# The normalised rows of a mixture-of-experts stage stored in natural order, with the permutation taken by TensorE's weight loads

## Chip, cores and metric

One core of a Trainium2 chip runs the whole program in one launch. The metric is device microseconds of that core, the median of three runs. TensorE is called PE, its loads of the stationary operand PEld, VectorE DVE, ScalarE ACT, GpSimd POOL, and the engine that issues most of the loads SP.

## The reference

A decoder layer over 512 tokens of width 1024, in float32: a mixer sublayer with a residual, then a routed mixture of experts (MoE) with a residual, then a last norm. The change is at the seam between the two.

```python
h = rmsnorm(x, norm2_g[l])                      # 512 x 1024
grp_prob = softmax(t @ w_grp + b_grp)           # 4 groups, the best one is taken
exp_logits = t @ w_exp + b_exp                  # 16 experts, 4 to a group, the best two of the group
...
for e in range(N_EXPERTS):                      # 16
    hid = silu(t @ w1[e]) * (t @ w3[e])         # 1024 -> 512
    out = out + gate[:, e:e + 1] * (hid @ w2[e])
```

## The kernel before

The engines' programs are written out by hand, one function for each engine, with semaphores between them; nothing is scheduled by a tool. Tokens are in four tiles of 128 (TT = 4), the width in eight blocks of 128 (KD = 8).

**Matmuls in three parts.** Every large float32 product is made of three passes in a reduced float32 form (fp32r): a tensor is split into a high part, copied by ACT, and a low part, subtracted by DVE, and `three` (L1257) multiplies high by high, high by low and low by high. Weights come in chunks of 1 MB into six raw slots, and are split into four slots `w_hi`, `w_lo` (ACT L496, DVE L820).

**A permuted contraction.** The MoE weights w1 and w3, and the router weights, are read as `(p k) n -> p k n` with k = 8 (L100, L101): partition p of block k holds row 8p + k of the matrix. So the activations that meet them must stand with feature 8p + k on partition p of block k. Before the change this permutation is made where the normalised row is written. In the loop over token tiles behind the last projection of the mixer (`w_o1`), DVE adds the residual (L1049), takes the root's reciprocal (L1053), and writes `h2_nat[t]` (L1054): it reads the row with a step of eight elements, as it does the norm's weights, and writes eight contiguous blocks of 128.

**Who reads h2_nat.** (1) PE turns it, block by block: `turn_h2` (L1287) makes eight transposes for each tile, with a block of `h2_nat` as stationary operand and the identity moving; ACT copies the result out (L684), and `route` (L1298) multiplies it by the router weights. PE's order is written out: tile 0 and 1 of `w_o1`, `turn_h2(0)`, tile 2, `route(0)`, `turn_h2(1)`, tile 3, `route(1)`, `turn_h2(2)`, `turn_h2(3)`, `route(2)`, `route(3)`. (2) ACT and DVE split it into `rows_hi`, `rows_lo` (L689, L1039), which `gather` (L1403) uses as stationary operands against one-hot matrices: that collects the tokens of the experts 0 and 1, 64 matmuls of 256 columns. (3) POOL scatters its rows to `spread_rows` in DRAM with indirect DMAs (L439), once the routing is known (`pos_known`, L1151). For the experts from 2 on POOL loads a block of 128 rows from there (L447) into `block_rows`, and `turn_block` (L1416) makes eight transposes of it on PE.

**The expert loop.** Expert 0 and 1 run from the gather. PE's `body` (L1482) is then: transposes of the hidden values of the expert before (L1429, four), w1 of this expert, `turn_block` for the next (eight transposes), w3, and w2 of the expert before: 72 matmuls of 512 columns and 12 transposes for each expert. There are 14 calls of `turn_block`. Some overflow experts run only when an expert has more than 128 tokens.

Of the kernel before, what the change touches and what calls it, by code (L numbers as in the profile page):

```python
# [25 lines left out]
P = 128  # L26
SEQ, D = 512, 1024
TT = SEQ // P
KD = D // P
# [16 lines left out]
MUL, ADD, SUB = ALU.mult, ALU.add, ALU.subtract  # L46
# [41 lines left out]
def trunk(nc, x, norm1_g, w_in, conv_a_w, w_a_out, conv_b_w, conv_b_b, lru_wa, lru_ba, lru_wx,  # L88
# [21 lines left out]
    with ExitStack() as ctx:  # L110
        def sb(name, shape, dt=F32):
            return ctx.enter_context(nc.sbuf_tensor(name, shape, dt))

        def sem(name):
            return ctx.enter_context(nc.semaphore(name))
# [18 lines left out]
        ident = sb("ident", [P, P])  # L134
# [4 lines left out]
        stat = sb("stat", [P, 8, TT])  # L139
# [18 lines left out]
        m_rows = m[:, :].rearrange("p (t d) -> p t d", d=D)  # L158
        mt = m[:, :].rearrange("p (k s) -> p k s", s=SEQ)
        flat = {n: t[:, :, :].rearrange("p a b -> p (a b)") for n, t in (("ta", ta), ("tb", tb), ("tc", tc), ("td", td))}  # L160
        norm2_row, final_row = flat["tb"][:, 0:D], flat["tb"][:, D:2 * D]
        h2_nat = [flat["td"][:, 0:D], flat["td"][:, D:2 * D], flat["ta"][:, D:2 * D], flat["ta"][:, 0:D]]
        block_rows = [flat["td"][:, 0:D], flat["td"][:, D:2 * D]]
# [12 lines left out]
        one_hot = h_hi[:, 4:4 + TT, 2 * P:4 * P]  # L176
# [3 lines left out]
        rows_hi = y_hi[:, :, :].rearrange("p (t a) s -> p t (a s)", t=TT)  # L180
        rows_lo = y_lo[:, :, :].rearrange("p (t a) s -> p t (a s)", t=TT)
# [7 lines left out]
        def s(name):  # L189

            if name not in named:
                named[name] = sem(name)
            return named[name]
# [10 lines left out]
        def dve_reads(j):  # L204
            return sum(reader[k] in ("dve", "both") for k, _, _ in JOBS[:j + 1])
# [27 lines left out]
        def block_bank(h):  # L233
            return ps[:, 4 + 2 * h:6 + 2 * h, :].rearrange("p a (k s) -> p (a k) s", s=P)

        def block_of(tokens, h):
            return tokens[:, :, h * P:(h + 1) * P]

        def gate_of(g):

            return tb if g == 5 else sg

        def bank(j, q):
            return 4 * (j % 2) + q

        def col(name, i):
            r = ROWS[name] + i
            return cols[:, r:r + 1]
# [559 lines left out]
        def _(dve):  # L808
            made = [0]
            steps = [0]  # L810
            V = nc.vector

            def link(ins):

                steps[0] += 1
                ins.then_inc(s("dve_step"), 1)
                dve.wait_ge(s("dve_step"), steps[0])
# [47 lines left out]
            for k in range(KD):  # L865
                if k == 4 or k == 6:
# [3 lines left out]
                                       in1=h_hi[:, k, :], op0=MUL, op1=SUB).then_inc(s("h_lo"), 1)  # L870
# [28 lines left out]
            for j, (kind, arg, n) in enumerate(JOBS):  # L899
                split_for(j)  # L900
                title = TITLES[j]
                if kind == "a_x":
# [8 lines left out]
                    for tap in (1, 2):  # L911
                        more(j)
                        for q in range(4):
                            dve.wait_ge(s("conv_a"), 4 * (tap - 1) + q + 1)
                            V.scalar_tensor_tensor(out=td[:, q, tap:], in0=tc[:, q, 0:SEQ - tap],
                                                   scalar=col("conv_a_w", 4 * (2 - tap) + q), in1=td[:, q, tap:],
                                                   op0=MUL, op1=ADD).then_inc(s("conv_a"), 1)
# [8 lines left out]
                elif kind == "c_u":  # L926

                    dve.wait_ge(s("c_u"), 4)
                    for q, w in enumerate(WINDOWS):
                        src, step = tb, 1  # L930
                        for lv in range(q + 1):
# [7 lines left out]
                                                    op0=MUL, op1=SUB))  # L939
                        V.tensor_tensor(td[:, q, 0:16], tc[:, q, 0:16], tb[:, q, 0:16], SUB).then_inc(s("pooled"), 1)  # L940
                    lo_of(td, "pooled_hi", "pooled_lo", 4)
                elif kind == "pool":
                    wait_job(dve, j)
                    for q in range(4):
                        dve.wait_ge(s("y_c_hi"), q + 1)
                        V.scalar_tensor_tensor(out=y_lo[:, 4 + q, :], in0=ps[:, bank(j, q), :], scalar=col("pool_scale", q),
                                               in1=y_hi[:, 4 + q, :], op0=MUL, op1=SUB).then_inc(s("y_c_lo"), 1)
                    dve.wait_ge(s("y_c_lo"), 4)
                    dve.sem_inc(dve_read, 1)
                elif kind in ("a_out", "c_out", "b_out"):  # L950
# [4 lines left out]
                    for q in range(4):  # L955
                        o = mt[:, 4 * arg + q, :]
# [7 lines left out]
                    else:  # L964
# [3 lines left out]
                        for q in range(4):  # L968
                            o = mt[:, 4 * arg + q, :]
                            ins = V.tensor_tensor(o, o, sig[:, q, :], ADD)  # L970
# [4 lines left out]
                    if kind == "b_out":  # L975
                        for q in range(4):
                            k = 4 * arg + q
# [4 lines left out]
                elif kind in ("b_x0", "b_x1"):  # L982
                    g = arg // N - 3
                    wait_job(dve, j)
                    for tap in (1, 2, 3):
                        for q in range(4):
                            c = 4 * g + q
                            if tap == 1:
                                dve.wait_ge(s(f"x_b{g}_tap"), q + 1)
                            else:  # L990
                                dve.wait_ge(s(f"x_b{g}_sum"), 4 * (tap - 2) + q + 1)
                            ins = V.scalar_tensor_tensor(out=ta[:, q, tap:], in0=ps[:, bank(j, q), 0:SEQ - tap],
                                                         scalar=col("conv_b_w", (3 - tap) * KD + c), in1=ta[:, q, tap:],
                                                         op0=MUL, op1=ADD)
# [33 lines left out]
                elif kind == "w_o" and arg == 0:  # L1028
                    wait_job(dve, j)
                    dve.wait_ge(s("x_again"), 16)  # L1030
                    for t in range(TT):
                        o = m_rows[:, t, 0:N]
# [4 lines left out]
            def h2_lo(t):  # L1037
                dve.wait_ge(s("h2_hi"), t + 1)
                V.tensor_tensor(rows_lo[:, t, :], h2_nat[t], rows_hi[:, t, :], SUB).then_inc(s("h2_lo"), 1)  # L1039
# [3 lines left out]
            for t in range(TT):  # L1043
                if t < TT - 1:
                    dve.wait_ge(s("w_o_tile"), t + 1)
                else:
                    dve.wait_ge(sub_used, MIX_SUBS)
                o = m_rows[:, t, N:D]
                V.tensor_tensor(o, o, ps[:, bank(j, t), :], ADD).then_inc(s("x_mid"), 1)  # L1049
                dve.wait_ge(s("sq2"), t + 1)  # L1050
                V.tensor_scalar(stat[:, 1, t:t + 1], stat[:, 0, t:t + 1], 1.0 / D, EPS, MUL, ADD).then_inc(s("ms2"), 1)
                dve.wait_ge(s("root2"), t + 1)
                link(V.reciprocal(stat[:, 3, t:t + 1], stat[:, 2, t:t + 1]))  # L1053
                V.scalar_tensor_tensor(out=h2_nat[t].rearrange("p (k q) -> p k q", k=KD),  # L1054
                                       in0=m_rows[:, t, :].rearrange("p (q k) -> p k q", k=KD), scalar=stat[:, 3, t:t + 1],
                                       in1=norm2_row.rearrange("p (q k) -> p k q", k=KD), op0=MUL, op1=MUL).then_inc(s("h2"), 1)
                if t:
                    h2_lo(t - 1)
            c0, i0 = MIX_CHUNKS, MIX_SUBS
# [5 lines left out]
            for t in range(TT):  # L1065
                dve.wait_ge(s("logits"), t + 1)
                ins = V.tensor_tensor(logit[:, t, :], ps[:, bank(JOB["w_o1"], t), 0:20], b_r[:, :], ADD)
# [16 lines left out]
            for k in range(2):  # L1084
                if k:
                    link(V.scalar_tensor_tensor(out=rt[:, 8, :, :], in0=rt[:, 10, :, :], scalar=-3.0 * BIG, in1=rt[:, 8, :, :],
                                                op0=MUL, op1=ADD))
# [24 lines left out]
            for k in (2, 3):  # L1112
                link(V.scalar_tensor_tensor(out=cnt[:, 1, :], in0=count, scalar=float(k * P), in1=cnt[:, 1, :],
                                            op0=ALU.is_gt, op1=ADD))
# [139 lines left out]
        def _(pe):  # L1254
            T = nc.tensor
# [12 lines left out]
            for t in range(TT):  # L1268
# [5 lines left out]
                for k in range(KD - 1):  # L1274
                    ins = turn_x(t, k)
# [3 lines left out]
            for t in range(TT):  # L1279
                ins = turn_x(t, KD - 1)  # L1280
# [6 lines left out]
            def turn_h2(t):  # L1287
                pe.wait_ge(s("h2"), t + 1)
                if t == 0:
                    pe.wait_ge(dve_read, dve_reads(JOB["w_o0"]))  # L1290
                if t >= 2:
                    pe.wait_ge(s("h2_t"), t - 1)
                for k in range(KD):
                    ins = T.transpose(ps[:, bank(JOB["w_o0"], 2 * (t % 2) + k // 4), (k % 4) * P:(k % 4 + 1) * P],
                                      h2_nat[t][:, k * P:(k + 1) * P], ident[:, :])
                ins.then_inc(s("h2_turned"), 1)

            def route(t):  # L1298
# [9 lines left out]
            for j, (kind, arg, n) in enumerate(JOBS):  # L1308
# [8 lines left out]
                if kind in ("lru_r0", "lru_i0", "lru_r1", "lru_i1", "pool"):  # L1317
# [11 lines left out]
                    for q in range(4):  # L1329
                        c = slice(q * P, (q + 1) * P)  # L1330
                        ins = three(ps[:, bank(j, q), :], w_hi[:, slot, a, c], w_lo[:, slot, a, c],
                                    y_hi[:, y0 + q, :], y_lo[:, y0 + q, :], True, True)
                    ins.then_inc(s("lru_r_done") if kind[:5] == "lru_r" else sub_used, 1)
                    continue
                if kind == "w_o" and arg == 1:

                    for t in range(TT):
                        for i in range(4):
                            if t == 0:
                                sub_ready(sub[0] + i)  # L1340
                            for k in range(2):
                                kk = 2 * i + k
                                c = slice(t * P, (t + 1) * P)
                                slot = (sub[0] + i) % SUB_SLOTS
                                ins = three(ps[:, bank(j, t), :], h_hi[:, kk, c], h_lo[:, kk, c],
                                            w_hi[:, slot, k, :], w_lo[:, slot, k, :], kk == 0, kk == KD - 1)
# [23 lines left out]
                for i in range(n):  # L1370
# [8 lines left out]
                    for k in range(2):  # L1379
                        kk = 2 * i + k  # L1380
                        first, last = kk == 0, kk == 2 * n - 1
                        for q in range(4):
                            c = slice(q * P, (q + 1) * P)
                            if kind == "w_o":
                                ins = three(ps[:, bank(j, q), :], h_hi[:, kk, c], h_lo[:, kk, c],
                                            w_hi[:, slot, k, :], w_lo[:, slot, k, :], first, last)
                            else:
                                ins = three(ps[:, bank(j, q), :], w_hi[:, slot, k, c], w_lo[:, slot, k, c],
                                            rhs_hi[:, y0 + kk, :], rhs_lo[:, y0 + kk, :], first, last)
# [6 lines left out]
            for t in range(TT + 1):  # L1396
                o = ps[:, rb, t * NE:(t + 1) * NE]
                for u in range(min(t + 1, TT)):
                    ins = T.matmul(o, ltri[:, :] if u == t else ones16[:, :], routed16[:, u, :],
                                   start=(u == 0), stop=(u == min(t, TT - 1)))  # L1400
            ins.then_inc(s("ranked"), 1)

            def gather(h):  # L1403

                if h == 0:
                    pe.wait_ge(s("slots"), 1)
                    pe.wait_ge(s("h2_lo"), TT)
                for k in range(4):
                    o = half_bank(h)[:, k, :]
                    c = slice((4 * h + k) * P, (4 * h + k + 1) * P)  # L1410
                    for t in range(TT):
                        T.matmul(o, rows_hi[:, t, c], one_hot[:, t, :], start=(t == 0), stop=False)
                        ins = T.matmul(o, rows_lo[:, t, c], one_hot[:, t, :], start=False, stop=(t == TT - 1))
                ins.then_inc(s("sel_got"), 1)

            def turn_block(b, h, loads):  # L1416

                pe.wait_ge(s("sel_lo"), b - 1)
                pe.wait_ge(s(f"block_in{h}"), 16 * loads)
                for k in range(KD):  # L1420
                    ins = T.transpose(block_bank(h)[:, k, :], block_rows[h][:, k * P:(k + 1) * P], ident[:, :])  # L1421
                ins.then_inc(s("sel_got"), 1)

            def turn_hid(b, first=False):
# [113 lines left out]
```

## Time and profile before

| | us |
|---|---|
| median of 3 runs | 833.82 (833.75 to 838.48) |
| profiled execution, its own time | 833.5 |
| its span in the profile | 831.9 |

The span is 1.6 us less than the execution's own time; sums below start from 833.5. Times in the views are microseconds from the start of the span. A line such as `x8` in a timeline merges eight instructions; its second number is from the start of the first to the end of the last. PE's records overlap, since matmuls are pipelined: what one costs in a stream is the distance between starts, not its recorded duration. PEclk is the clock granted to PE as a share of full speed: 1.00 is 2.4 GHz, 0.50 is 1.2 GHz. The expert loop with full speed runs from about 540 to 800 us, the routing from 455 to 536.

### The profile page before, as it was taken

The page shows a single profiled execution, that of the slowest core. Times are in us where ns is not written, and L with a number is a line of the kernel's source. Part 1 is how long each engine was busy: PE and PEld are TensorE (multiplying, and loading weights), DVE is VectorE, ACT ScalarE, POOL GpSimd, SP SyncE. Part 2 cuts the span into 40 slices and gives each one's busy share as a digit, 9 for nine tenths or more (in the row PEclk, how much of TensorE's full clock was granted, in tenths as well). Part 3 has the DMA queues.
Part 4 walks back from the last instruction along what each step waited for, and adds up shares of the span by engine and source line. Part 5 has one row for each costly group of instructions (what it writes and reads, how often), then busy time and mean ns, then how long its engine had stood idle before and what let it go on. Part 6 is the DMA issues. An engine that isn't in the chain of part 4 may idle for free.

```text
span 831.9 us, 9771 instructions
## 1 busy us (share of the span) xinstructions
PE 765.8 (92%) x3515; PEld 636.9 (77%) x3515; DVE 574.2 (69%) x679; ACT 450.0 (54%) x534; POOL 50.2 (6%) x81
## 2 busy tenths in 40 slices
PE   3999999999999999999999959399999999999950
PEld 3888888888888888888888857388888888888840
DVE  5526465335479747596554678399999999999956
ACT  5322225123456245664322446288888888888842
POOL 4000100000000000000000005000000000000022
PEclk9999999999999999999999959699999999999995
DMA  9612698633321333214237008889999999999936
GB/s 311 251 64 101 232 355 298 253 102 102 101 102 52 127 101 102 102 51 152 102 102 252 1 21 314 336 315 389 417 418 417 420 409 418 417 417 399 344 132 222
DMA packets 51042, 191.71 MB, mean 230 GB/s; under 512 B 3512, under 2 KB 6192, under 8 KB 42560
## 3 DMA queue, kind: packets, MB, share of 16 engines
q1 hardware_dynamic: 42976, 148.65, 47.2%
q0 software_dynamic: 7936, 42.58, 14.2%
q8 instruction: 22, 0.36, 0.2%
q14 instruction: 12, 0.10, 0.0%
q10 hardware_dynamic: 96, 0.03, 0.0%
HBM read 176.56 MB, written 30.41 MB: 249 GB/s over the span
## 4 chain that ended last, share of the span: by engine, by line
PE 81%; issue 9%; DMA 5%; DVE 2%; POOL 1%; ACT 1%; SPq 0%; DVEq 0%; POOLq 0%; ACTq 0%
PE ps L1259 26%; PE ps L1261 26%; PE ps L1260 26%; PE ps L1421 2%; DMA spread_rows<-ta,pos_i 2%; DMA raw<-in_w_in_dram 1%; POOL spread_rows L439 1%; DMA td<-spread_rows 1%; PE ps L1429 1%; DMA expert_rows<-td 1%; DMA raw<-expert_rows,pos_i 1%; DVE m L1238 0%; DVE m L970 0%; DVE h_lo L869 0%; DVE h_lo L979 0%
## 5 line engine op out<-in xcount | busy, mean ns | idle before, releaser
L820 DVE TENSOR_TENSOR w_lo<-raw,w_hi 128x1024 fp32r<-128x1024 f32 (+1 forms) x275 | 328.8, 1220 | 186.1 <-ACT w_hi L496 179.4
L496 ACT ACTIVATE w_hi<-raw 128x1024 fp32r<-128x1024 f32 (+1 forms) x275 | 288.1, 1059 | 231.3 <-PE ps L1261 228.6
L1259 PE MATMUL ps<-w_hi,h_hi 128*128 128x512 f32 x448 | 177.5, 396 | 2.0 <-DVE h_lo L1146 1.4
L1259 PE MATMUL ps<-h_hi,w_hi 128*128 128x512 f32 x448 | 175.3, 391 | 3.1 <-DVE h_lo L869 3.1
L1261 PE MATMUL ps<-h_hi,w_lo 128*128 128x512 f32 x448 | 175.0, 391 | 0.0
L1260 PE MATMUL ps<-h_lo,w_hi 128*128 128x512 f32 x448 | 175.0, 391 | 0.0
L1261 PE MATMUL ps<-w_hi,h_lo 128*128 128x512 f32 x448 | 174.9, 391 | 0.0
L1260 PE MATMUL ps<-w_lo,h_hi 128*128 128x512 f32 x448 | 174.8, 390 | 0.0
L1259 PEld LDWEIGHTS ps<-h_hi,w_hi 128*128 128x128 f32 x448 | 84.6, 189 | 21.1 <-DVE h_lo L869 3.3
L1259 PEld LDWEIGHTS ps<-w_hi,h_hi 128*128 128x128 f32 x448 | 84.5, 189 | 19.0 <-DVE h_lo L1146 1.7
L1261 PEld LDWEIGHTS ps<-h_hi,w_lo 128*128 128x128 f32 x448 | 84.5, 189 | 17.8
L1260 PEld LDWEIGHTS ps<-h_lo,w_hi 128*128 128x128 f32 x448 | 84.6, 189 | 17.4
L1261 PEld LDWEIGHTS ps<-w_hi,h_lo 128*128 128x128 f32 x448 | 84.2, 188 | 17.8
L1260 PEld LDWEIGHTS ps<-w_lo,h_hi 128*128 128x128 f32 x448 | 84.4, 188 | 16.5
L1259 PE MATMUL ps<-y_hi,w_hi 128*128 128x512 f32 x148 | 57.7, 390 | 0.0
L1260 PE MATMUL ps<-y_lo,w_hi 128*128 128x512 f32 x148 | 57.6, 389 | 0.0
L1261 PE MATMUL ps<-y_hi,w_lo 128*128 128x512 f32 x148 | 57.6, 389 | 0.0
L1259 PEld LDWEIGHTS ps<-y_hi,w_hi 128*128 128x128 f32 x148 | 27.8, 188 | 6.1 <-issue 0.4
L1261 PEld LDWEIGHTS ps<-y_hi,w_lo 128*128 128x128 f32 x148 | 27.8, 188 | 5.8
L1260 PEld LDWEIGHTS ps<-y_lo,w_hi 128*128 128x128 f32 x148 | 27.8, 188 | 5.7
L1135 DVE TENSOR_TENSOR h_lo<-ps,h_hi 128x1024 fp32r<-128x1024 f32 x14 | 17.2, 1226 | 15.5 <-ACT h_hi L729 15.5
L1421 PE MATMUL ps<-ident,td 128*128 128x128 f32 x112 | 15.4, 283 | 12.9 <-DMA td<-spread_rows 12.9
(223 smaller groups left out, 573.0 us busy)
## 6 DMA issues: line engine op xcount, KB each, us to landing
raw<-in_moe_w_dram SPq DMA_DIRECT2D x96, 1024.0 KB, 7.2
raw<-in_w_in_dram SPq DMA_DIRECT2D x28, 1024.0 KB, 5.1
expert_rows<-tc POOLq DMA_DIRECT2D x15, 512.0 KB, 7.9
td<-spread_rows POOLq DMA_DIRECT2D x14, 512.0 KB, 8.1
raw<-in_w_b_out_dram SPq DMA_DIRECT2D x4, 1024.0 KB, 4.9
raw<-in_w_o_dram SPq DMA_DIRECT2D x4, 1024.0 KB, 5.4
m<-in_x_dram SPq DMA_DIRECT2D x4, 512.0 KB, 5.2
raw<-in_w_a_out_dram SPq DMA_DIRECT2D x2, 1024.0 KB, 24.7
```

The lines of the kernel that those rows point to most:

```text
L439: nc.gpsimd.indirect_dma_start(out=spread_dram[:, :], out_offset=bass.IndirectOffsetOnAxis(ap=pos_i[:, k, t:t + 1], axis=0), in_=h2_nat[t] ...
L496: nc.scalar.activation(w_hi[:, dst_slot, 0:cols_n, :], src, ACT.Copy).then_inc(hi_made, 1)
L820: V.tensor_tensor(w_lo[:, slot, 0:n, :], src, w_hi[:, slot, 0:n, :], SUB).then_inc(lo_made, 1)
L1135: V.tensor_tensor(block_of(h_lo, h), block_bank(h), block_of(h_hi, h), SUB).then_inc(s("sel_lo"), 1)
L1259: T.matmul(o, a_hi, b_hi, start=start, stop=False)
L1260: T.matmul(o, a_hi, b_lo, start=False, stop=False)
L1261: return T.matmul(o, a_lo, b_hi, start=False, stop=stop)
L1421: ins = T.transpose(block_bank(h)[:, k, :], block_rows[h][:, k * P:(k + 1) * P], ident[:, :])
L1429: ins = T.transpose(ps[:, 1, k * P:(k + 1) * P], hid[:, k * P:(k + 1) * P], ident[:, :])
```

## The change

`h2_nat` is written in natural order, with contiguous reads and writes on DVE. Each PE instruction that reads it, or a copy of it (`rows_hi`, `rows_lo`, `block_rows`), as stationary operand takes every eighth column instead of 128 adjacent ones. The count and the order of the instructions, their waits, the DMAs and the bytes that they move are the same on every engine; only these operands' steps differ. So what the router and the experts get is the same as before.

```diff
+        def kth(token_rows, k):
+            return token_rows.rearrange("p (q k) -> p k q", k=KD)[:, k, :]
...
-                V.scalar_tensor_tensor(out=h2_nat[t].rearrange("p (k q) -> p k q", k=KD),
-                                       in0=m_rows[:, t, :].rearrange("p (q k) -> p k q", k=KD), scalar=stat[:, 3, t:t + 1],
-                                       in1=norm2_row.rearrange("p (q k) -> p k q", k=KD), op0=MUL, op1=MUL).then_inc(s("h2"), 1)
+                V.scalar_tensor_tensor(out=h2_nat[t], in0=m_rows[:, t, :], scalar=stat[:, 3, t:t + 1], in1=norm2_row,
+                                       op0=MUL, op1=MUL).then_inc(s("h2"), 1)
...                                                      # turn_h2
-                                      h2_nat[t][:, k * P:(k + 1) * P], ident[:, :])
+                                      kth(h2_nat[t], k), ident[:, :])
...                                                      # gather
-                    c = slice((4 * h + k) * P, (4 * h + k + 1) * P)
                     for t in range(TT):
-                        T.matmul(o, rows_hi[:, t, c], one_hot[:, t, :], start=(t == 0), stop=False)
-                        ins = T.matmul(o, rows_lo[:, t, c], one_hot[:, t, :], start=False, stop=(t == TT - 1))
+                        T.matmul(o, kth(rows_hi[:, t, :], 4 * h + k), one_hot[:, t, :], start=(t == 0), stop=False)
+                        ins = T.matmul(o, kth(rows_lo[:, t, :], 4 * h + k), one_hot[:, t, :], start=False, stop=(t == TT - 1))
...                                                      # turn_block
-                    ins = T.transpose(block_bank(h)[:, k, :], block_rows[h][:, k * P:(k + 1) * P], ident[:, :])
+                    ins = T.transpose(block_bank(h)[:, k, :], kth(block_rows[h], k), ident[:, :])
```

## Rows read from the trace of the kernel before

**Rows 1.** The page's slices of the span: PE, its clock, DMA.

```profile
PE   3999999999999999999999959399999999999950
...
PEclk9999999999999999999999959699999999999995
DMA  9612698633321333214237008889999999999936
```

**Rows 2.** Waits of PE from 536 to 805 us: who waited for whom, total, times, longest.

```profile
PE ps L1421 <- DMA td<-spread_rows: 12.9, 1, 12.9
PE ps L1259 <- DVE h_lo L1146: 1.4, 1, 1.4
```

**Rows 3.** Busy time by stretch: PE, PEld, DVE, ACT, POOL, PEclk, DMA share, GB/s.

```profile
553.00:571.00 18.00, 18.00 (x87) 15.01 (x86) 16.86 (x16) 15.58 (x18) 1.07 (x2) 1.00 1.01 388
```

**Rows 4.** Timeline of PE around one `turn_block`, and the next one: start, length.

```profile
555.16 0.39 PE L1261 MATMUL ps<-w_hi,h_lo 128*128 128x512 f32 x1
555.39 1.03 PE L1421 MATMUL ps<-ident,td 128*128 128x128 f32 x8
556.18 0.48 PE L1259 MATMUL ps<-w_hi,h_hi 128*128 128x512 f32 x1
556.49 0.40 PE L1260 MATMUL ps<-w_lo,h_hi 128*128 128x512 f32 x1
...
573.08 1.03 PE L1421 MATMUL ps<-ident,td 128*128 128x128 f32 x8
```

**Rows 5.** Records of single weight loads, by line: durations min/median/max, first and last start.

```profile
L1421 PEld LDWEIGHTS ps<-ident,td x112: 138/140/230, 536.1 to 768.4; 128*128 128x128 f32 x112
L1304 PEld LDWEIGHTS ps<-w_r,tc x64: 187/192/333, 466.9 to 487.3; 128*128 128x128 f32 x64
```

**Rows 6.** Timeline of PE, `route(0)` at the full clock, and what follows it.

```profile
467.17 1.85 PE L1304 MATMUL ps<-w_r,tc 128*128 128x20 f32 x16
468.87 1.07 PE L1294 MATMUL ps<-ident,td 128*128 128x128 f32 x8
```

**Rows 7.** Groups of DVE's instructions by line and form: count, busy us, mean ns.

```profile
L1244 DVE SCALAR_TENSOR_TENSOR raw<-m,stat,tb 128x1024 f32<-128x1024 f32 x4 | 5.1, 1284 | 0.1
L1054 DVE SCALAR_TENSOR_TENSOR td<-m,stat,tb 128x1024 f32<-128x1024 f32 x2 | 4.5, 2234 | 0.1
L1054 DVE SCALAR_TENSOR_TENSOR ta<-m,stat,tb 128x1024 f32<-128x1024 f32 x2 | 4.4, 2218 | 0.1
```

**Rows 8.** Timeline of PE where it waits for L1054, and behind it.

```profile
460.75 1.09 PE L1294 MATMUL ps<-ident,td 128*128 128x128 f32 x8 [0.51 <-DVE td L1054]
...
480.10 1.09 PE L1294 MATMUL ps<-ident,ta 128*128 128x128 f32 x8 [2.08 <-DVE ta L1054]
481.03 6.67 PE L1304 MATMUL ps<-w_r,tc 128*128 128x20 f32 x32
```

**Rows 9.** Timeline of DVE at the last token tile and at the end of the routing.

```profile
475.45 0.69 DVE L1049 TENSOR_TENSOR m<-m,ps 128x512 f32<-128x512 f32 x1 [2.06 <-PE ps L1261]
...
477.98 2.07 DVE L1054 SCALAR_TENSOR_TENSOR ta<-m,stat,tb 128x1024 f32<-128x1024 f32 x1
...
487.74 0.18 DVE L1067 TENSOR_TENSOR sg<-ps,b_r 128x20 f32<-128x20 f32 x1 [3.02 <-PE ps L1304]
...
502.46 0.17 DVE L1151 CAST pos_i<-pos_two 128x8 int32<-128x8 f32 x1
```

**Rows 10.** Timeline of POOL, the first scatter.

```profile
502.92 1.04 POOL L439 DMA_INDIRECT spread_rows<-td,pos_i  x1 [63.40 <-DVE pos_i L1151]
```

**Rows 11.** Timeline of PE, the first `turn_block`.

```profile
536.18 1.94 PE L1421 MATMUL ps<-ident,td 128*128 128x128 f32 x8 [12.93 <-DMA td<-spread_rows]
```

**Rows 12.** Busy time by stretch (columns as in rows 3), the last two routes.

```profile
480.00:481.00 1.00, 0.90 (x8) 0.90 (x9) 1.00 (x2) 0.92 (x1) 0.00 (x0) 1.00 0.00 0
481.00:482.00 1.00, 1.00 (x9) 1.00 (x7) 1.00 (x2) 0.91 (x2) 0.00 (x0) 0.61 0.00 0
482.00:488.00 6.00, 5.70 (x27) 5.59 (x27) 2.11 (x7) 5.32 (x6) 0.00 (x0) 0.50 0.00 0
```

**Rows 13.** Timeline of PE, the second half of the gather: two of its 64 matmuls.

```profile
502.94 0.28 PE L1412 MATMUL ps<-h_hi,y_hi 128*128 128x256 f32 x1
503.06 0.28 PE L1413 MATMUL ps<-h_hi,y_lo 128*128 128x256 f32 x1
```

## The prediction, made before the changed kernel had run

> **What bounds the kernel now.** I read the slices of the span first [rows 1]: PE stands at 9 tenths nearly throughout, with one hole in the middle, where the tokens are routed and scattered. So there are two regimes, and each edit has to be priced in its own.
>
> In the expert loop the waits of PE from 536 to 805 us are two [rows 2]: 12.9 us for the first block of scattered rows, and 1.4 us near the end. Over one expert's 18 us PE is busy for all 18, at the full clock [rows 3]. The DMA engines are busy too (share 1.01 in the same row), but nothing on PE waits for them. So here PE's order of instructions is the time: each nanosecond that a `turn_block` takes longer is a nanosecond of the kernel, 14 times over.
>
> In the routing the end is set by a chain: the last tile of `w_o1` on PE, DVE's L1049 at 475.45, its root, L1054 at 477.98, the transposes at 480.10, the routes until 487.7, DVE's small steps until `pos_i` is written at 502.46, POOL's scatters from 502.92, and the load of the first block, for which PE waits until 536.18 [rows 8 to 11]. PE has 12.93 us to spare ahead of 536.18 [rows 11]; the gather and the experts 0 and 1 lie in front of that gap and are off the chain.
>
> **What the change removes.** L1054 reads two streams with a step of 32 bytes and takes 2234 and 2218 ns; the same form with adjacent elements, L1244, takes 1284 ns [rows 7]. Written naturally L1054 should take the latter: 0.94 us less for each of four tiles. Tile 0: PE stands 0.51 us for it [rows 8], which go; the rest of the 0.94 us finds PE still in tile 1 of `w_o1`. Tiles 1 and 2: PE waits for neither, so nothing. Tile 3: PE stands 2.08 us for it [rows 8], and it comes right behind L1049 and the root, so the whole 0.94 us is on the chain. DVE's chain behind it starts from the logits of the last route [rows 9], so it moves with them. Gain: 0.51 + 0.94 = 1.45, say 1.4 us. The scatters send the same rows of 4 KB from the same tiles.
>
> **What it adds.** Nothing in number or order; the weight loads of 112 transposes in `turn_block`, 32 in `turn_h2`, and 64 matmuls in the gather read one column in eight. No PE instruction of the trace does this, so its price is bounded from what stands near.
>
> First, what a transpose costs now. Eight of them start at 555.39, the matmul behind them at 556.18 is recorded with a wait, and the next at 556.49, which is one matmul's distance of 0.23 later; (556.49 - 0.23 - 555.39) / 8 = 109 ns each [rows 4]. The load overlaps the matmul of the one before. How long is the load by itself? In `route` the moving operand has only 20 columns, so the loads set the pace: (468.87 - 467.17) / 16 = 106 ns for a load of 128 adjacent columns [rows 6]. Those loads are recorded with 187 to 192 ns, the transposes' with 138 to 140 [rows 5], 50 ns less, so a transpose's load is about 56 ns. It is hidden, with some 53 ns to spare, below the 109 ns.
>
> Lower bound of the extra: zero, if every eighth column is read no slower than an adjacent one, or up to twice as slow (2 x 56 = 112, at the edge of 109). Upper bound: the time that DVE takes for one strided element, 2226 / 1024 = 2.17 ns [rows 7], times 128 columns = 278 ns for a load, 169 ns above 109. Between them stands what the step adds on DVE: (2226 - 1284) / 1024 = 0.92 ns for an element, or 118 ns for 128 columns; on top of a load of 56 to 106 ns that is 174 to 224 ns, 199 in the middle. The load would then set the pace, with 90 ns more than now. I take this value, since the step has one measured price in this trace, and a store that has to fetch a new place for each element pays per fetch, whoever asks.
>
> The Trainium skill, SBUF — State Buffer, in the section Door 1: The DMA port swizzle, says that SBUF has lines of 16 bytes and that each access which crosses to a new line pays. The DVE rows agree (1284 against 2226 ns for a step of two lines [rows 7]); on PE no row here shows it. The skill's Vector Engine (DVE) Microarchitecture Reference, section 5.2 Measured stream behaviour on trn2, gives 1.75 ns a column where both sources step by 72 or more words; an estimate from that page's figure is 224 ns a load, and the sum below would come to 846 us.
>
> In the expert loop: 13 blocks of eight transposes at the full clock, 104 x 0.090 = 9.4 us. The first block, at 536.18, runs at half clock with some 0.22 us a transpose, which hides a load of 199 ns: nothing. ACT and DVE behind a `turn_block` have w3's 24 matmuls as cover, so only PE's own time counts. The four transposes of hidden values (L1429) are not touched.
>
> In the routing: `turn_h2(0)` and `turn_h2(1)` stand ahead of tile 3 of `w_o1`, and `turn_h2(3)` is on the chain itself; `turn_h2(2)` falls into PE's idle 2.08 us. 24 x 0.090 = 2.2 us. The gather's matmuls start every 120 ns (502.94, 503.06) [rows 13], so its loads of 199 to 224 ns would lengthen it by at most 64 x 0.104 = 6.7 us: covered by the 12.93 us. With the upper bound of 278 ns it is 10.1 us, still covered; were that cover gone, all of it would count.
>
> **The sum**, against the profiled execution's own 833.5 us (its span and 1.6 us around it; the median of the runs is 833.8, 0.3 above): 833.5 - 1.4 + 9.4 + 2.2 = 843.7 us. That is 1.2% more. A measurement of this kernel tells about 1% from no change, 8.3 us.
>
> **Rivals.**
>
> 1. The loads stay hidden: a little faster. Place: below the transposes' 109 ns. It decides as long as a strided load takes less than about 109 ns, under twice the 56 of now. For it: the cover of 53 ns is real, and a load of `route` is a full 106 ns without its 128 columns being far apart, so PE need not be held up by the store. Against: DVE's step of eight nearly doubles its time, and DVE asks for elements more slowly than PE. Price: -1.4 us, and one thing more. The clock falls at about 481.2 us (a mean of 0.61 from 481 to 482) [rows 12], and the last two routes, 32 records in 6.67 us [rows 8], run almost wholly at 1.2 GHz, 3.3 us each against 1.7 at 2.4 GHz [rows 6]. With L1054 shorter they start about 1.5 us sooner, at 479.5; if the clock falls at the same moment, `route(2)` is done before: -1.6 us. 833.5 - 1.4 - 1.6 = 830.5 us. If the clock holds through `route(3)` too, 828.9. In the forecast's case the longer transposes use up this lead, and the routes begin where they did.
> By the Trainium skill, TensorE: Matmul & The Clock Gate, section LDWEIGHTS (loading the stationary operand), a load takes its number of columns over 1.2 GHz, 107 ns here, with nothing in it for their distance; that rule is this rival, and the loads of `route` agree with its figure.
>
> 2. The loads come out, but by little: 115 to 170 ns for each, where the array's own pace covers most of the step. Middle 145 ns, 36 ns above 109: 833.5 - 1.4 + 104 x 0.036 + 24 x 0.036 = 836.7 us. For it: the margin of 53 ns is not small. Against: no row gives such a size.
>
> 3. The expert loop doesn't feel it, since DMA is the next bound: its share is 1.01 [rows 3]. Then only the routing's terms count: 833.5 - 1.4 + 2.2 = 834.3 us. Against: PE has no wait for a load in 14 experts [rows 2], and ACT's splits and DVE's are behind PE, not ahead.
>
> **How the numbers follow.** Forecast (a load of 170 ns or more, PE exposed, 840 to 856 us): 0.50. Rival 1: 0.34. Rival 2: 0.11. Rival 3: 0.05. The high end is the upper bound, 278 ns: 104 x 0.169 = 17.6, the first block's 8 x 0.06 = 0.5, 24 x 0.169 = 4.1, less 1.4: 854.3, and I go to 856 for what a slower clock in the routing could add. The low end is rival 1 with the clock held, 828.9, so 829. The forecast's own range is 840 to 856. Slower by over 1% begins at 842.2, a load of about 188 ns: most of the forecast's 0.50, 0.45 in all. Faster by over 1% (below 825.5) would need a gain that no row offers: 0.03. Within 1%: 0.52, made of rivals 1 to 3 and the forecast's low part.
>
> **What would show it.** Right: the transposes of L1421 (line numbers move by three or four) start 170 to 230 ns apart in the expert loop, their loads are recorded longer, an expert's turn (573.08 - 555.39 = 17.69 now [rows 4]) is about 0.7 us longer, and PE still has no waits there; L1054 takes 1.28 us. Wrong: eight transposes still take 0.87 us, which is rival 1; then the routes, the clock's fall against the start of `route(2)`, and `pos_i` 1.4 to 3 us sooner, decide the size. If the transposes take longer but the experts' turn doesn't, it is rival 3. The gather's distance of 120 ns is a second reading of the same load, with a matmul of 256 columns above it. If PE's gap ahead of the first block has gone, the gather's cover was too thin, and the sum is missing a term.

## The result, and the profile after

The changed kernel is faster: 824.97 us median of four runs (822.2 to 826.3) against 834.71 of before (four runs, the three that stand ahead and one more), ratio 0.989 with a 95% interval of 0.986 to 0.992, so 9.7 us less by the medians and 9.1 by the ratio. The forecast was 843.7 us, with a range from 829 to 856. With further runs of both kernels on another chip the ratio was 0.989 again (0.985 to 0.994). The profiled execution took 826.12 us, its span 824.5: 7.4 us less than the 831.9 before.

The slices of the span, as in [rows 1]:

```profile
PE   3999999999999999999999969999999999999960
...
PEclk9999999999999999999999968999999999999995
DMA  9722699822331232414226107899999999999936
```

The hole in the middle has shrunk to one slice of 6. The waits of PE from 530 to 800 us, as in [rows 2]:

```profile
PE ps L1262 <- DVE h_lo L1149: 1.4, 1, 1.4
```

The 12.9 us for the first scattered block are gone. DVE's short instruction is not what removed them, since `pos_i` was written no earlier (503.36 against 502.46 in [rows 9]). Timeline of DVE at the four token tiles and at `pos_i`:

```profile
456.24 0.69 DVE L1053 TENSOR_TENSOR m<-m,ps 128x512 f32<-128x512 f32 x1 [0.75 <-PE ps L1264]
...
476.11 0.69 DVE L1053 TENSOR_TENSOR m<-m,ps 128x512 f32<-128x512 f32 x1 [2.24 <-PE ps L1264]
...
478.63 1.28 DVE L1058 SCALAR_TENSOR_TENSOR ta<-m,stat,tb 128x1024 f32<-128x1024 f32 x1
...
503.36 0.17 DVE L1154 CAST pos_i<-pos_two 128x8 int32<-128x8 f32 x1
```

Before, the first tile's L1049 had started at 454.91; this execution was 1.33 us later already when it came to the stage. From there to `pos_i` it took 47.12 us instead of 47.55.

Now the two places where PE reads every eighth column. Records of PE's weight loads by line and form (count, busy us, mean ns of one): the blocks, the gather, and the untouched transposes of the hidden values.

```profile
L1423 PEld LDWEIGHTS ps<-ident,td 128*128 128x128 f32 x112 | 14.7, 192 | 1.1
L1415 PEld LDWEIGHTS ps<-h_hi,y_lo 128*128 128x128 f32 x32 | 10.9, 340 | 0.0
...
L1431 PEld LDWEIGHTS ps<-ident,tb 128*128 128x128 f32 x64 | 7.9, 140 | 3.2 <-DVE tb L1145 1.3
```

A strided transpose load is recorded 52 ns longer (192 against 140). For the gather compare medians, since a mean mixes both clocks: 340 ns against 192 before, 148 longer. What this costs shows in the distances between starts. Timeline of PE, a `turn_block` in the loop and the next, as in [rows 4]:

```profile
548.26 1.05 PE L1423 MATMUL ps<-ident,td 128*128 128x128 f32 x8
549.07 0.48 PE L1262 MATMUL ps<-w_hi,h_hi 128*128 128x512 f32 x1
549.39 0.39 PE L1263 MATMUL ps<-w_lo,h_hi 128*128 128x512 f32 x1
...
566.01 1.05 PE L1423 MATMUL ps<-ident,td 128*128 128x128 f32 x8
```

(549.39 - 0.23 - 548.26) / 8 = 112.5 ns for a transpose, 109 before. A load that was some 56 ns (an estimate, from the records and the distance in `route`) is some 108 now by its record. That is right at the edge of its cover of 109 ns: the 3 ns more would also fit a load of 112. Timeline of PE in the second half of the gather, as in [rows 13]:

```profile
508.02 0.40 PE L1414 MATMUL ps<-h_hi,y_hi 128*128 128x256 f32 x1
508.25 0.41 PE L1415 MATMUL ps<-h_hi,y_lo 128*128 128x256 f32 x1
508.50 0.40 PE L1414 MATMUL ps<-h_hi,y_hi 128*128 128x256 f32 x1
```

240 ns apart instead of 120: the load of an fp32r block, 106 to 120 ns before, is 240 now and sets the pace. The gather starts at 496.18 and gives way to w1 of expert 0 at 511.86, where before it ran from 495.29 to 504.38: 15.7 us instead of 9.1, 6.6 us more work. Yet the expert loop begins earlier. POOL's timeline tells why. After, from the first scatter to the load of the blocks, with what it waited for:

```profile
508.96 0.95 POOL L443 DMA_INDIRECT spread_rows<-td,pos_i  x1 [0.30 <-issue]
...
512.74 0.95 POOL L443 DMA_INDIRECT spread_rows<-ta,pos_i  x1 [0.30 <-issue]
517.80 1.14 POOL L451 DMA_DIRECT2D td<-spread_rows  x2 [4.11 <-DMA spread_rows<-ta,pos_i]
```

The same in the kernel before:

```profile
508.07 4.07 POOL L439 DMA_INDIRECT spread_rows<-td,pos_i  x1 [0.30 <-issue]
...
514.95 0.95 POOL L439 DMA_INDIRECT spread_rows<-ta,pos_i  x1 [0.30 <-issue]
528.18 1.14 POOL L447 DMA_DIRECT2D td<-spread_rows  x2 [12.28 <-DMA spread_rows<-ta,pos_i]
```

The scatters are the same, and start 0.9 us later (503.82 against 502.92); they are done 10.4 us sooner. Of this 3.1 us lie in POOL's fifth instruction (0.95 us instead of 4.07), 8.1 in the transfers behind the last one: from its start (512.74, 514.95) to the load of the blocks it is 5.1 us instead of 13.2. Less the 0.9 us of the later start that makes 10.4. The DMA issues from 503 to 517 us (count, KB each, us to landing) show what stood beside them before:

```profile
raw<-in_moe_w_dram SPq DMA_DIRECT2D x2, 1024.0 KB, 7.8
spread_rows<-td,pos_i POOLq DMA_INDIRECT x4, 6.5
spread_rows<-ta,pos_i POOLq DMA_INDIRECT x4, 7.3
```

These medians mix early and late scatters. From 512 us on, the last four before:

```profile
spread_rows<-td,pos_i POOLq DMA_INDIRECT x2, 10.2
spread_rows<-ta,pos_i POOLq DMA_INDIRECT x2, 11.7
```

and after, from 503 to 517 us, with no weight load issued and all eight scatters fast:

```profile
spread_rows<-td,pos_i POOLq DMA_INDIRECT x4, 4.4
spread_rows<-ta,pos_i POOLq DMA_INDIRECT x4, 4.5
```

What asks for the weight loads is the order of the engines. ACT and DVE copy the gather's result out, then DVE splits w3 of expert 0 (four times L820, now L824), and only a split frees the raw slot into which SP loads w2 of expert 0 (SP's wait there is for DVE's `w_lo`). Before:

```profile
507.83 4.64 DVE L820 TENSOR_TENSOR w_lo<-raw,w_hi 128x1024 fp32r<-128x1024 f32 x4
...
510.72 2.32 SPq L284 DMA_DIRECT2D raw<-in_moe_w_dram  x2
```

After:

```profile
515.14 4.79 DVE L824 TENSOR_TENSOR w_lo<-raw,w_hi 128x1024 fp32r<-128x1024 f32 x4
...
518.03 2.47 SPq L288 DMA_DIRECT2D raw<-in_moe_w_dram  x2
```

With the longer gather the splits, and so the weight loads, come 7.3 us later, and the scatter, through at 517.80, has the DMA engines nearly to itself.

**Where the 7.4 us are**, between the two profiled executions: +1.33 ahead of the routing; -0.43 in it; from `pos_i` to the first `turn_block` 27.18 us (530.54 - 503.36) instead of 33.72, which is -6.54; from there to the second 17.72 (548.26 - 530.54) instead of 19.21, which is -1.49, since PE no longer comes out of an idle stretch at half clock (granted 0.50 from 536 to 539 us before, 1.00 from 530 us on now); +0.4 over the other twelve turns; and the tail from the last `turn_block` (761.02) to the end is 63.5 us instead of 64.2. Together -7.4.

### The profile page after: what moved, and what is told of

It reads as the page before. It is cut to its first block, busy times and chain, and to the rows that moved or that the text cites. A ratio compares the mean times of both kernels' runs of the same rounds, so it can differ in the third digit from the quotient of the medians.

```text
span 824.5 us, 9771 instructions
## 1 busy us (share of the span) xinstructions
PE 773.8 (94%) x3515; PEld 645.6 (78%) x3515; DVE 570.3 (69%) x679; ACT 449.5 (55%) x534; POOL 46.0 (6%) x81
## 4 chain that ended last, share of the span: by engine, by line
PE 92%; DVE 3%; DMA 3%; ACT 1%; issue 1%; SPq 0%; POOL 0%; POOLq 0%; DVEq 0%
PE ps L1262 29%; PE ps L1264 29%; PE ps L1263 29%; PE ps L1423 2%; DMA raw<-in_w_in_dram 1%; PE ps L1307 1%; PE ps L1414 1%; PE ps L1415 1%; PE ps L1431 1%; DMA expert_rows<-td 1%; DMA raw<-expert_rows,pos_i 1%; DVE m L1241 0%; PE ps L1297 0%; DVE w_lo L824 0%; DVE h_lo L873 0%
## 5 line engine op out<-in xcount | busy, mean ns | idle before, releaser
L824 DVE TENSOR_TENSOR w_lo<-raw,w_hi 128x1024 fp32r<-128x1024 f32 (+1 forms) x275 | 328.7, 1220 | 187.8 <-ACT w_hi L500 180.5
L1264 PEld LDWEIGHTS ps<-h_hi,w_lo 128*128 128x128 f32 x448 | 84.7, 189 | 17.7
L1014 DVE RECIPROCAL ta<-ta 128x512 f32<-128x512 f32 x8 | 26.8, 3353 | 0.3
```

The costliest lines, as they stand in the source:

```text
L824: V.tensor_tensor(w_lo[:, slot, 0:n, :], src, w_hi[:, slot, 0:n, :], SUB).then_inc(lo_made, 1)
L1014: link(V.reciprocal(ta[:, q, :], ta[:, q, :]))
L1264: return T.matmul(o, a_lo, b_hi, start=False, stop=stop)
```

## The experiments

Each time is compared with that of the kernel before, run beside it on the same chip.

**1. The gather alone strided.** The kernel before with two lines changed; DVE, routing and block transposes as before. The experts 0 and 1 get their features in another order, so the output is not the reference's.

```diff
-                        T.matmul(o, rows_hi[:, t, c], one_hot[:, t, :], ...)
-                        ins = T.matmul(o, rows_lo[:, t, c], one_hot[:, t, :], ...)
+                        T.matmul(o, kth(rows_hi[:, t, :], 4 * h + k), one_hot[:, t, :], ...)
+                        ins = T.matmul(o, kth(rows_lo[:, t, :], 4 * h + k), one_hot[:, t, :], ...)
```

> The kernel before with one edit: the 64 matmuls of the gather read every eighth column. Its rows stand permuted already, so the experts 0 and 1 get their features in another order; instructions, loads and stores are as many as before. Theory (delay): a gather matmul goes from 120 to 240 ns, PE reaches the experts 0 and 1 some 7 us later, so their weight loads collide less with the scatter; the block of expert 2 lands about 10 us sooner, PE's wait of 12.9 us goes to under 1, and the time falls by 6 to 8 us to 826 to 828. Rival (routing chain): the gain came from VectorE's shorter instruction and the sooner start of the scatter; the gather is then hidden or costs, and the time is 834 or more.

Measured: 824.93 us against 832.54, ratio 0.993 (0.990 to 0.995). PE waits for no block, and POOL had the scatter behind it at 517.37 (528.18 before). The slower gather by itself makes most of the gain, the 6 to 8 us less that were expected.

**2. The changed kernel without it.** Adjacent columns in the gather again; the rows stand in natural order now, so the experts 0 and 1 once more get another order of features.

```diff
-                        T.matmul(o, kth(rows_hi[:, t, :], 4 * h + k), one_hot[:, t, :], ...)
-                        ins = T.matmul(o, kth(rows_lo[:, t, :], 4 * h + k), one_hot[:, t, :], ...)
+                        c = slice((4 * h + k) * P, (4 * h + k + 1) * P)
+                        T.matmul(o, rows_hi[:, t, c], one_hot[:, t, :], ...)
+                        ins = T.matmul(o, rows_lo[:, t, c], one_hot[:, t, :], ...)
```

> The changed kernel with the gather alone put back to adjacent columns; its rows now stand in natural order, so the experts 0 and 1 get their features in another order. Theory (delay): the gather takes 120 ns a matmul again, the wait for the first scattered block is back at 11 to 13 us, and the time is that of before less VectorE's 1.4 us plus 0.4 us of transposes: 832 to 834. Rival (routing chain): it keeps the gain or adds to it, 818 to 826.

Measured: 831.49 against 832.54, ratio 0.998 (0.996 to 1.001): DVE's saving alone is not told from nothing (1 us less, as expected). The waits of PE from 500 to 545 us:

```profile
PE ps L1424 <- DMA td<-spread_rows: 10.5, 1, 10.5
```

That is a little under the 11 to 13 us expected. The wait is back, and with it the time.

**3. The gather twice over, adjacent columns.** More work for PE, nothing strided, the same result.

```diff
-                    for t in range(TT):
+                    for t in list(range(TT)) * 2:
```

> The kernel before, the gather's matmuls issued twice over with adjacent columns (the second pass writes the same values again): 128 instead of 64, about 7.7 us more work on TensorE at the full clock. Theory (delay): what the loads read doesn't matter, only how late the experts' weights are asked for. The wait for the block falls below 2 us and the time by 5 to 8 us, to 826 to 829, although TensorE does more. Rival (a strided read itself helps, for instance by leaving the store's ports free): 834 to 842.

Measured: 827.4 against 832.54, ratio 0.994 (0.992 to 0.996). PE has no wait for the block. This run parts the delay from the stride: 64 added matmuls, each thrown away by the next pass, make the kernel 5 us faster. That it gains less than the strided gather fits its longer delay: its first `turn_block` starts at 532.38, that of run 1 at 530.08.

**4. The loads held back instead.** Fast gather; SyncE's queue waits for the scatters ahead of the first load of an expert's w2 (a constant that stays fulfilled afterwards).

```diff
+                if not last:
+                    sp.wait_ge(s("spread"), 16 * 2 * TT)
                 for i in range(2):
                     down_chunk(c0 + (i if last else 4 + i), turn, e - 1, i)
```

> The kernel before, adjacent columns everywhere; the queue on SyncE waits for all eight scatters ahead of the loads of expert 0's w2, so no weight load is issued between the two of expert 1's w3 and the end of the scatter. Theory (delay): the scatter meets no loads, is done about 514 to 516 us, the block of expert 2 is in at about 520, before TensorE is through with w1 of expert 1 (523.3); TensorE's wait goes while its gather stays short, so more is gained than by the change: 818 to 822, unless the held loads then come too late for w2 of expert 0, which would show as a wait of its splits for a DMA. Rival (the scatter is slow by itself, by its descriptors on GpSimd): the wait stays near 12 us and the time at 834 or above.

Measured: 819.87 against 832.54, ratio 0.985 (0.982 to 0.988). The first two turns of PE:

```profile
524.41 1.06 PE L1423 MATMUL ps<-ident,td 128*128 128x128 f32 x8 [0.62 <-DMA td<-spread_rows]
542.17 1.03 PE L1423 MATMUL ps<-ident,td 128*128 128x128 f32 x8
...
552.35 0.50 PE L1261 MATMUL ps<-w_hi,h_hi 128*128 128x512 f32 x1 [0.97 <-DVE w_lo L822]
561.52 1.03 PE L1423 MATMUL ps<-ident,td 128*128 128x128 f32 x8
```

The block is there 12 us earlier than before and PE comes to it 6 us earlier than in the changed kernel. The second turn is 19.35 us instead of 17.7, the price of the held loads, 0.97 us of it the wait for `w_lo`. One detail missed: the scatter was through only at 519.84, not 514 to 516, for the most part since POOL's fifth took 4.08 us here as it does before. This run parts the two delays of the scatter: from its first start to its end it takes 16.4 us instead of 25.3, so the weight loads alone cost it 8.9 us.

**5. The blocks' transposes alone strided.** The kernel before with the last edit of the change only; the experts from 2 on get another order of features.

```diff
-                    ... block_rows[h][:, k * P:(k + 1) * P], ident[:, :])
+                    ... kth(block_rows[h], k), ident[:, :])
```

> The kernel before, only the 112 transposes of the scattered blocks read every eighth column; the blocks stand permuted already, so the experts from 2 on get their features in another order. If a strided load of a transpose costs about 105 ns (recorded 192 instead of 140), as the changed kernel's trace reads, it is still hidden below the transpose's own 109 ns: their distance goes to 112 ns at most, an expert's turn from 17.69 to 17.72 us, TensorE's wait for the first block stays at 11 to 13 us, and the time is that of before within 1 us of noise, at most 0.5 us more. If those 52 ns were paid, it would be 6 us more, 839.

One run: 834.23 us, before beside it 830.2 to 834.6. The timeline of PE:

```profile
556.74 1.05 PE L1425 MATMUL ps<-ident,td 128*128 128x128 f32 x8
574.46 1.05 PE L1425 MATMUL ps<-ident,td 128*128 128x128 f32 x8
```

A turn of 17.72 us against 17.69, and a wait of 11.8 us for the first block. The 52 ns are hidden, all but 3 to 4 a transpose.

**6. Two and four columns apart.** The kernel before; the gather's blocks are taken with a step of 2, or of 4 (experts 0 and 1 in another order of features).

```diff
+            return token_rows.rearrange("p (j q k) -> p (j) k q", k=2, q=P)[:, k // 2, k % 2, :]
```

> The kernel before, the gather reads every second column (8 bytes from one to the next, two in a line of 16 bytes); the experts 0 and 1 get their features in another order. If the price is paid for each new line of 16 bytes, as the Trainium skill has it (SBUF - State Buffer, Door 1), two columns share a line and a gather matmul stays near 120 ns; the wait of 12.9 us stays. If it is paid for each element that has no neighbour, it is 240 ns already.

> The kernel before, the gather reads every fourth column (16 bytes from one to the next, each in a line of its own); the experts 0 and 1 get their features in another order. By the rule of lines as by the rule of neighbours it should be 240 ns a matmul, as with a step of eight, and the wait gone; if it stays at 120 ns, the price comes only with a step above 16 bytes.

PE's timeline with a step of 2:

```profile
505.05 0.28 PE L1417 MATMUL ps<-h_hi,y_lo 128*128 128x256 f32 x1
505.17 0.28 PE L1416 MATMUL ps<-h_hi,y_hi 128*128 128x256 f32 x1
```

With a step of 4:

```profile
505.21 0.39 PE L1416 MATMUL ps<-h_hi,y_hi 128*128 128x256 f32 x1
505.44 0.39 PE L1417 MATMUL ps<-h_hi,y_lo 128*128 128x256 f32 x1
505.67 0.39 PE L1416 MATMUL ps<-h_hi,y_hi 128*128 128x256 f32 x1
```

A step of 2 keeps the 120 ns, a step of 4 gives 230. The median records of the loads say the same: 198 to 199 ns with a step of 2 (192 adjacent), 329 with a step of 4. The times, one run each, follow the delay once more: 836.2 us with PE waiting 10.9 us, and 824.86 with no wait, before at 831.7 beside them (830.2 to 834.6; why the first lies above this isn't shown). The Trainium skill, Advanced Engine Details and Errata, SBUF Cachelines, says that two hits on a line of 16 bytes are needed to hide the access; these three steps (two columns in a line, one, one) agree with it.

**7. Both gains together.** The changed kernel, but ScalarE and VectorE write the gather's copies permuted, so that the gather reads adjacent columns (its edit as in run 2), ScalarE's last such copy stands behind the copy of the last turned tile, and SP's queue has the hold of run 4.

```diff
-                nc.scalar.activation(rows_hi[:, t, :], h2_nat[t], ACT.Copy)
+                nc.scalar.activation(by_block(rows_hi[:, t, :]), by_column(h2_nat[t]), ACT.Copy)
...
-                V.tensor_tensor(rows_lo[:, t, :], h2_nat[t], rows_hi[:, t, :], SUB)
+                V.tensor_tensor(by_block(rows_lo[:, t, :]), by_column(h2_nat[t]), by_block(rows_hi[:, t, :]), SUB)
```

> The changed kernel with two more edits: the high and low parts for the gather are written permuted by ScalarE and VectorE (strided reads there, four times about 1 us more on each, and the last copy moved behind the last turned tile's), so that the gather reads adjacent columns at 120 ns; and SyncE's queue waits for the eight scatters ahead of expert 0's w2, as in the run with the hold. The theory has both gains add: the hold's 12 to 13 us and VectorE's 1.4 us, 816 to 820 where before is 832.5. Rival: the strided reads of ScalarE and VectorE delay the router, and it is 820 to 823, no better than the hold alone.

Measured: 820.95 against 831.73, ratio 0.985 (0.982 to 0.988), no better than the hold alone, and above the 816 to 820 expected. That is the rival's figure, but not for its reason: from the first tile to `pos_i` it took 47.18 us, against 47.54 in run 4, so the router lost nothing. It gained only 0.4 us of the 1.4: the clock had fallen to 1.2 GHz ahead of `turn_h2(3)` (at about 479.2 us, the transposes start at 479.72).

**8. The changed kernel again, a shorter hold, and the hold on the changed kernel.** The second waits on a semaphore of the first four scatters; the third has run 4's edit.

```diff
+                    sp.wait_ge(s("spread0"), 16 * TT)
```

> The changed kernel again, beside the runs of this call. By the theory's sum it stands 0 to 2 us below the run with the strided gather alone (824.9), 822 to 826, and 8 us below before.

> The kernel before with the hold on SyncE's queue shortened: it waits for the first four of the eight scatters instead of all. With the full hold TensorE's wait for the block was 0.6 us, but ScalarE then waited 8.5 us in all for held weight loads and the first two experts' turns came out some 1 us long each. Theory: shorter, the loads are in time and up to 2 us more are gained, 817 to 819; but if the last four scatters collide with them again, TensorE waits for the block once more by 3 to 6 us, 821 to 825.

> The changed kernel with the same full hold as before's variant. Its strided gather already delays the experts past the scatter, so the theory has nothing left for the hold to save: no wait for the block in either, 823 to 827, not the 820 of the hold with a fast gather. If the hold's gain added to the change's (815), the two would not be one and the same gain.

The changed kernel: 825.82 against 833.29. The shorter hold: 834.34, ratio 1.001 (0.999 to 1.003), nothing gained, worse than the 821 to 825 expected. POOL and PE there:

```profile
515.65 0.95 POOL L441 DMA_INDIRECT spread_rows<-ta,pos_i  x1 [0.30 <-issue]
531.43 1.14 POOL L450 DMA_DIRECT2D td<-spread_rows  x2 [14.82 <-issue]
```

```profile
537.90 1.94 PE L1424 MATMUL ps<-ident,td 128*128 128x128 f32 x8 [13.88 <-DMA td<-spread_rows]
```

The DMA issues of that kernel from 508 to 532 us (count, KB each, us to landing):

```profile
raw<-in_moe_w_dram SPq DMA_DIRECT2D x6, 1024.0 KB, 9.6
...
spread_rows<-ta,pos_i POOLq DMA_INDIRECT x3, 12.8
spread_rows<-td,pos_i POOLq DMA_INDIRECT x2, 11.0
```

The first held load goes out at 512.18 us, only 1.5 us later than the 510.72 of the kernel before, and the six of 1 MB run beside the last scatters, which take 11 to 13 us to land, no less than before (10.2 to 11.7). Those are what PE waits for, so a hold that ends before them is hardly one. The hold on the changed kernel: one run, 825.39 us, no wait for the block. It takes away nothing that the slow gather hasn't taken away: the two are one gain.

## Why the prediction was wrong

- **What bounds the kernel now.** Right for the expert loop: PE still has no waits in it, and its turn decides. The chain through the routing was read rightly up to the scatter. Its last link, from `pos_i` to the first block, was taken as a fixed 33.7 us. It was not: from `pos_i` to the load of the block it shrank from 25.7 us to 14.4, and what follows is now PE's own work. Weight loads that come with PE's own progress had made up 8 to 9 us of it (8.1 by the changed kernel's trace, 8.9 by run 4), and POOL's fifth instruction 3.1.
- **The gather.** This is the step that failed and turned the sign: the gather's length was called covered by the 12.93 us, and priced at nothing. Run 1 has it alone: -7.6 us. Its own length was priced right (240 ns for a load, 199 to 278 in the text; 6.6 us more, at most 6.7 forecast). But the cover was made by what the gather lets start. A longer gather fills the gap from one side and, by putting off the loads of the experts 0 and 1, shortens it from the other. Runs 1 to 4 show it, each in another way. The gain is luck as far as the change goes: it was made for DVE's instruction, and what pays is that it makes PE slower at the right place. The last sentence on what would be wrong named a gap that has gone, but as a cover too thin, that is as a loss.
- **A strided transpose load** was taken at 199 ns, 90 above the transpose's 109. This is the second step that failed, and the larger error of the sum: 11.6 us in two terms. The load is some 108 ns, twice that of adjacent columns, and paid with 3 ns. The term of 9.4 us was 0.4, and run 5 shows it alone. The term of 2.2 us for `turn_h2` was about 0.1: at the full clock eight strided transposes take 0.90 and 0.96 us in the tiles 0 and 1, where they took 0.93 and 0.91, and 1.00 in tile 3 of run 2. Rival 1 had this part right, edge included (2 x 56 = 112). What misled was the price for one element from DVE, added to PE's: a factor of two fits both of PE's loads (56 to 108, and 106 to 120 up to 240 ns). The 118 ns fit the gather's (106 + 118 = 224) but not the transposes', which grew by 52. DVE's own factor was 1.7 (2226 against 1284 ns), so neither its nanoseconds nor its factor carried over as they stood. Why a transpose's load is half as long, strided or not, stays open.
- **One slip in the working**: with 224 ns a load the sum comes to 846.8 us, not 846; nothing hangs on it.
- **L1054**: 1.28 us, as said, 0.94 less. Of the 1.4 us gained in the routing 0.43 arrived. In the profiled execution the clock fell at 479.9 us, ahead of the last `turn_h2`, which took 1.76 us to the first route (481.74 - 479.98) instead of 0.93; in run 2, the same code up to the gather, it fell at about 480.6, `turn_h2(3)` took 1.0 us, and the stage from the first tile to `pos_i` 45.2 us, 2.3 less than before. Rival 1 said that the lead would save 1.6 us more; that holds only if the clock falls late enough, and it did in one of four traces of this code (45.2 us there, 47.1 in the three of the changed kernel, with and without the hold).
- **The range** ended at 829, since no case in it had the scatter's end move with PE.

Left open: the median's 9 us are more than the spans' 7.4 and than run 1's 7.6; whether VectorE's part makes up the difference is within the intervals and was not settled.

POOL's long scatter instruction has a companion in every trace, though no run sets it apart. In the seven kernels with a short gather (the one before among them) the fifth or sixth takes 2.6 to 4.2 us, and it is each time the first that starts after DVE has begun its four splits L820, which read both operands from the on-chip buffer (508.07 against 507.83 before; 0.1 to 0.8 us after it in all seven). In the other six the splits begin only after the last scatter has started (515.14 against 512.74), and every scatter takes 0.95 to 1.04 us. So these 3 us may well be PE's doing too, since the splits stand behind the gather; the held loads make no difference to them (4.08 us in run 4).

## What to carry over

A gap in which an engine waits for a transfer is not a store of free time: ask which transfers share the engines with it, and which instruction of the waiting engine sets them off. Where a small transfer on the path meets large prefetches that have slack, order them by a wait in the queue of the prefetches; here one wait gained more than the change that did it by chance, and it has to span the last part of the small transfer. A weight load with a step of 4 or 8 columns took about twice as long here, and that is free as long as the doubled load stays below the matmul over it.

## What the runs showed of the hardware

- Matmuls of 256 columns, each with a weight load of 128 fp32r columns: 120 ns apart at steps of 1 and 2, 230 to 240 ns at 4 and 8. With the clock at 1.2 GHz they are 246 ns apart at a step of 8, and 213 ns with adjacent columns, so the strided load hardly minds that clock.
- An indirect DMA on POOL took 2.6 to 4.2 us instead of 0.95 where it started during DVE's run of subtractions with both operands in the on-chip buffer (seven traces of thirteen; seen together, not tested apart).
- ScalarE pays for a step too: the copy of 128x1024 with a step of eight took 2.07 to 2.16 us in run 7, against 1.06 us. Timeline of ScalarE there:

```profile
464.40 2.15 ACT L703 ACTIVATE y_hi<-td 128x1024 fp32r<-128x1024 f32 x1
```
